# A two-layer PEER kernel: fetches of the aside tokens spread wider, and every eighth low part given to GpSimd

### Which function is being tuned?

```python
def peer_ffn(x, w_query, sub_keys, u_tab, v_tab):
    ...
        # per token: 8 heads x 16 experts out of 128 x 128
        gate = jax.nn.softmax(best, axis=-1)
        u = u_tab[idx]
        h = jax.nn.gelu(jnp.einsum('bthkd,btd->bthk', u, xi).astype(jnp.float32), approximate=False)
        w = (gate * h).astype(xi.dtype)
        return jnp.einsum('bthk,bthkd->btd', w, v_tab[idx])
```

### Which lines change?

- `FOUND` goes from 4 to 5 buffers for fetched rows; GpSimd issues the first five `v` row fetches as soon as the picks are placed, ahead of the wait for the hidden values set aside.
- The 64 mixes are placed at `v` slabs 5 to 118, one in 115/64 slabs, before 10 to 108, one in 25/16. The merge goes from slab 115 to 122.
- `middle` gets a third buffer (`MID`), and its two parts are made one slab earlier.
- The small product that makes a mix's weight moves from VectorE to ScalarE (`weigh`).
- The low part of `v` slabs 18, 26, ..., 106 (12 a layer) is made by GpSimd. It stands in GpSimd's list behind the two fetches that follow the last mix placed at least four slabs ahead (`LOW_BEHIND`).

Two hunks that only add the semaphore `weighed` to lists of names are left out.

```diff
@@ -181,7 +181,7 @@
...
         for i in range(NK):
-            add_slab(k, k.dram["peer_v"][l, i].unsqueeze(1), 1, D, k.lo_dve, (0, SKEW))
+            add_slab(k, k.dram["peer_v"][l, i].unsqueeze(1), 1, D, k.lo_pool if i in POOL_LOWS else k.lo_dve, (0, SKEW))
         if l == 0:
@@ -1276,7 +1276,8 @@
...
 STAGED = 8
-FOUND = 4
+FOUND = 5
+MID = 3
 GROUPS = TD // GROUP
@@ -1294,8 +1295,10 @@
...
 V_BANK = (4, 5, 6, 7, 3, 2, 0, 1)
-PICK_AT = {10 + n * 25 // 16: n for n in range(PICKS)}
-MERGE_AT = 115
+PICK_AT = {5 + n * 115 // 64: n for n in range(PICKS)}
+MERGE_AT = 122
+POOL_LOWS = range(18, 114, 8)
+LOW_BEHIND = {max(n for p, n in PICK_AT.items() if p <= v - 4): v for v in POOL_LOWS}
 PAIR_AT = {slab_of(g): (g, g + 1) for g in range(0, GROUPS, 2)}
@@ -1340,7 +1343,7 @@
...
         gate_16 = k.sb(ctx, "pe_gate_16", [P, TD], F16)
-        middle = k.sb(ctx, "pe_middle", [P, 2, 2, TD], F32R)
+        middle = k.sb(ctx, "pe_middle", [P, MID, 2, TD], F32R)
         count = k.sb(ctx, "pe_count", [P, NK], I32)
@@ -1531,13 +1534,13 @@
...
                     cols = hi[:, (v0 + v) % RING, c * P:(c + 1) * P]
-                    pe.matmul(k.bank[V_BANK[c]][:, 0:2 * TD], cols, middle[:, v % 2].rearrange("p s t -> p (s t)"),
+                    pe.matmul(k.bank[V_BANK[c]][:, 0:2 * TD], cols, middle[:, v % MID].rearrange("p s t -> p (s t)"),
                               start=(v == 0), stop=False, skip_group_check=True)
...
                     return pe.matmul(low_sum(c), lo[:, (v0 + v) % RING, SKEW + c * P:SKEW + (c + 1) * P],
-                                     middle[:, v % 2, 0], start=False, stop=(v == NK - 1), skip_group_check=True)
+                                     middle[:, v % MID, 0], start=False, stop=(v == NK - 1), skip_group_check=True)
 
@@ -1601,12 +1604,21 @@
...
             def _(pool):
+                def fetch(n):
+
+                    pool.indirect_dma_start(found[:, n % FOUND], None, v_rows,
+                                            bass.IndirectOffsetOnAxis(ap=picks[:, 0, n:n + 1], axis=0),
+                                            element_offset=l * NK * NK * D)\
+                        .then_inc(picked[n % FOUND].sem, 16)
+
                 pool.memset(keys, 0.0).then_inc(zeroed.sem, 1)
...
                 pool.wait_ge(placed.sem, placed.at(16 * ASIDE))
+                for n in range(FOUND):
+                    fetch(n)
                 for x in range(2):
@@ -1615,10 +1627,10 @@
...
                         .then_inc(picked[n % FOUND].sem, 16)
-                    pool.indirect_dma_start(found[:, n % FOUND], None, v_rows,
-                                            bass.IndirectOffsetOnAxis(ap=picks[:, 0, n:n + 1], axis=0),
-                                            element_offset=l * NK * NK * D)\
-                        .then_inc(picked[n % FOUND].sem, 16)
+                    if n >= FOUND:
+                        fetch(n)
+                        if n - FOUND in LOW_BEHIND:
+                            split_lo(k, pool, v0 + LOW_BEHIND[n - FOUND])
                 pool.wait_ge(mixed.sem, mixed.at(PICKS))
@@ -1682,9 +1694,15 @@
...
                         act.wait_ge(gated.sem, gated_before(v))
-                    if v >= 2:
-                        act.wait_ge(k.eaten, v0 + v - 1)
-                    act.activation(middle[:, v % 2, 0], hidden[:, v], ACT.Copy).then_inc(m_hi.sem, 1)
+                    if v >= MID:
+                        act.wait_ge(k.eaten, v0 + v - MID + 1)
+                    act.activation(middle[:, v % MID, 0], hidden[:, v], ACT.Copy).then_inc(m_hi.sem, 1)
+
+                def weigh(n):
+
+                    act.wait_ge(picked[n % FOUND].sem, picked[n % FOUND].at(32 * (n // FOUND) + 32))
+                    act.activation(weight[:, n:n + 1], seen[:, n:n + 1], ACT.Copy,
+                                   scale=picks[:, 2, n:n + 1].bitcast(F32)).then_inc(weighed.sem, 1)
 
@@ -1699,10 +1717,12 @@
...
 
-                    if V0 <= n < SLABS - 2:
-                        split_middle(n - V0 + 2)
+                    if V0 <= n < SLABS - MID:
+                        split_middle(n - V0 + MID)
                     if n < SLABS - 1:
                         split_hi(k, act, s0 + n + RING)
+                    if n - V0 in PICK_AT:
+                        weigh(PICK_AT[n - V0])
                     if n == 3 or n == 7:
@@ -1725,8 +1745,8 @@
...
                                 low_gates(g + 2)
-                        if i >= NK - 2:
-                            split_middle(i - NK + 2)
+                        if i >= NK - MID:
+                            split_middle(i - NK + MID)
                 for c in range(KD):
@@ -1845,14 +1865,12 @@
...
                     dve.wait_ge(m_hi.sem, m_hi.at(v + 1))
-                    dve.tensor_tensor(middle[:, v % 2, 1], hidden[:, v], middle[:, v % 2, 0].bitcast(F32), ALU.subtract)\
+                    dve.tensor_tensor(middle[:, v % MID, 1], hidden[:, v], middle[:, v % MID, 0].bitcast(F32), ALU.subtract)\
                         .then_inc(m_lo.sem, 1)
...
 
-                    dve.wait_ge(picked[n % FOUND].sem, picked[n % FOUND].at(32 * (n // FOUND) + 32))
-                    ordered([dve.tensor_tensor(weight[:, n:n + 1], seen[:, n:n + 1], picks[:, 2, n:n + 1].bitcast(F32),
-                                               ALU.mult)])
+                    dve.wait_ge(weighed.sem, weighed.at(n + 1))
                     if n == 0:
@@ -1900,12 +1918,12 @@
...
                         split_lo(k, dve, u0 + i + RING)
-                    if i >= NK - 2:
-                        split_middle(i - NK + 2)
+                    if i >= NK - MID:
+                        split_middle(i - NK + MID)
                 for v in range(NK):
-                    if v + 2 < NK:
-                        split_middle(v + 2)
-                    if v < NK - 2:
+                    if v + MID < NK:
+                        split_middle(v + MID)
+                    if v < NK - 2 and v + RING not in POOL_LOWS:
                         split_lo(k, dve, v0 + v + RING)
@@ -1927,8 +1945,9 @@
...
         x.advance(8 * NK // STAGED)
-    for x in picked:
-        x.advance(32 * PICKS // FOUND)
+    for r, x in enumerate(picked):
+        x.advance(32 * len(range(r, PICKS, FOUND)))
+    weighed.advance(PICKS)
     for x in (bent, m_hi, m_lo):
...
     gated.advance(NK - LEAD - 1)
```

More of the change, by code:

```diff
@@ L1325, in peer @@
              "ranked", "turned", "equal", "hotted", "lowered", "summed", "spread", "applied", "bent", "gated", "m_hi", "m_lo", "folded",
-             "placed", "mixed", "added", "merged", "halved", "joined", "returned")
+             "placed", "weighed", "mixed", "added", "merged", "halved", "joined", "returned")
     (q_act, q_dve, zeroed, keyed, scored, s_act, s_dve, counted, raised, powered, ranked, turned, equal, hotted,
-     lowered, summed, spread, applied, bent, gated, m_hi, m_lo, folded, placed, mixed, added, merged, halved, joined,
+     lowered, summed, spread, applied, bent, gated, m_hi, m_lo, folded, placed, weighed, mixed, added, merged, halved, joined,
      returned) = (k.sig(f"pg_{x}" if x in BOTH else f"pe_{x}") for x in names)
```

### Where does the old version spend its time?

The page is one execution under the profiler, slowest core; times in us unless marked ns, Lnnn a source line. Parts: engine busy times, 40 slices in busy tenths (PEclk is TensorE's granted clock), DMA queues, the critical chain, the costliest instruction groups (busy, mean ns, idle before and its releaser), DMA issues. The chain is left out here.

```text
span 2096.6 us, 37782 instructions
## 1 busy us (share of the span) xinstructions
PE 2047.1 (98%) x13979; PEld 1892.5 (90%) x13979; DVE 1622.0 (77%) x3108; ACT 1229.3 (59%) x2579; POOL 1065.6 (51%) x604
## 2 busy tenths in 40 slices
PE   9899999999999999999999999999999999999999
PEld 8789998888999999877998888899999988997888
DVE  7658986677699998666698677769999878557776
ACT  6555577777555555644456777755555555555443
POOL 2217977777577771011697777756777315000000
PEclk9999999999999999999999999999999999999999
DMA  5145665555799998553565555569999856335554
GB/s 171 57 155 168 203 196 182 181 181 182 252 354 352 360 363 272 155 161 122 166 199 178 187 180 189 183 211 345 365 358 364 310 172 219 102 120 172 192 191 151
DMA packets 151095, 451.78 MB, mean 215 GB/s; under 512 B 20720, under 2 KB 25584, under 8 KB 150912
## 3 DMA queue, kind: packets, MB, share of 16 engines
q1 hardware_dynamic: 127936, 381.64, 54.6%
q0 software_dynamic: 22688, 67.72, 8.8%
q10 hardware_dynamic: 288, 0.01, 0.0%
HBM read 439.14 MB, written 9.44 MB: 214 GB/s over the span
## 5 line engine op out<-in xcount | busy, mean ns | idle before, releaser
L250 ACT ACTIVATE hi<-raw 128x1024 fp32r<-128x1024 f32 (+2 forms) x705 | 737.8, 1047 | 384.1 <-PE bank L1499 103.0
L259 POOL TENSOR_TENSOR lo<-raw,hi 128x1024 fp32r<-128x1024 f32 x256 | 619.0, 2429 | 198.1 <-ACT hi L250 196.2
L259 DVE TENSOR_TENSOR lo<-raw,hi 128x1024 fp32r<-128x1024 f32 (+2 forms) x449 | 543.2, 1213 | 178.5 <-ACT hi L250 177.3
L1534 PE MATMUL bank<-pe_middle,hi 128*128 128x384 f32 x2048 | 415.5, 344 | 11.0 <-DVE pe_middle L1848 10.3
L1534 PEld LDWEIGHTS bank<-pe_middle,hi 128*128 128x128 f32 x2048 | 348.1, 189 | 19.7 <-DVE pe_middle L1848 19.1
L1488 PE MATMUL bank<-xx,hi 128*128 128x512 f32 x1176 | 302.3, 396 | 0.0
L1499 PEld LDWEIGHTS bank<-xx,lo 128*128 128x128 f32 x2048 | 270.4, 189 | 13.6
L1499 PE MATMUL bank<-xx,lo 128*128 128x256 f32 x2048 | 281.4, 280 | 0.0
L1539 PE MATMUL bank<-pe_middle,lo 128*128 128x192 f32 x2048 | 266.8, 271 | 0.0
L1539 PEld LDWEIGHTS bank<-pe_middle,lo 128*128 128x128 f32 x2048 | 265.7, 191 | 0.0
L1615 POOL DMA_INDIRECT pe_seen<-pe_aside,pe_picks x128 | 203.2, 1587 | 117.9 <-DVE pe_sums_aside L1861 59.3
(11 more groups left out here) (431 smaller groups left out, 3403.1 us busy)
## 6 DMA issues: line engine op xcount, KB each, us to landing
raw<-in_peer_u SPq DMA_DIRECT2D x256, 512.0 KB, 3.5
raw<-in_peer_v SPq DMA_DIRECT2D x256, 512.0 KB, 5.8
raw<-in_w_gate_up SPq DMA_DIRECT2D x44, 512.0 KB, 4.1
raw<-in_w_in SPq DMA_DIRECT2D x34, 512.0 KB, 4.4
raw<-in_gla_w_in SPq DMA_DIRECT2D x24, 512.0 KB, 4.5
raw<-in_w_down SPq DMA_DIRECT2D x22, 512.0 KB, 3.6
raw<-in_w_query SPq DMA_DIRECT2D x16, 512.0 KB, 3.5
pe_aside<-pe_stage SPq DMA_DIRECT2D x32, 256.0 KB, 4.3
```

The lines of the kernel that those rows point to most:

```text
L250: act.activation(k.hi[:, n % RING, at_hi:at_hi + x * e], k.raw[:, n % RAW, 0:x * e], ACT.Copy).then_inc(k.hi_done, 1)
L259: eng.tensor_tensor(k.lo[:, n % RING, at_lo:at_lo + x * e], k.raw[:, n % RAW, 0:x * e], k.hi[:, n % RING, at_hi:at_hi + x * e].bitcast(F32 ...
L1534: pe.matmul(k.bank[V_BANK[c]][:, 0:2 * TD], cols, middle[:, v % 2].rearrange("p s t -> p (s t)"), start=(v == 0), stop=False, skip_group_c ...
```

### What were the times without the change?

| | |
|---|---|
| time, median (range) | 2096.22 us (2093.57 to 2097.07) |
| span of the profiled execution | 2096.6 us |
| TensorE busy, matmul | 2047.1 us (98%) |
| VectorE busy | 1622.0 us (77%) |
| ScalarE busy | 1229.3 us (59%) |
| GpSimd busy | 1065.6 us (51%) |
| idle before matmul L1534, of it for `pe_middle` from VectorE | 11.0 us, 10.3 us |
| GpSimd, low part of one `u` slab (L259) | 2.43 us, 256 of them |
| the `v` stretches | about 544 to 849 us, and up to 1700 us in the second layer |
| in them, 30 us at a time (600 to 780 us) | VectorE busy 28.2 to 28.9 us, DMA share 0.94 to 0.98 |

### What did the forecast say?

The prediction took TensorE's 2.30 us a slab as the limit, bounding the gain by some 10 us a layer. Its sum was 2096 - 12 + 18 = 2102 us, with a range of 2084 to 2117.

### What happened to the run time?

Change in run time: +2.6%.

The kernel after takes 2151.64 us (median of 4 runs, 2149.06 to 2155.55), beside 2096.64 us before: a ratio of 1.0265, 95% interval 1.0249 to 1.0281, so 55 us slower. The profiled execution spans 2153.8 us.

The account below looks back on a forecast made before the run.

Parts of the forecast that it names:

- both terms of its sum: Second-weight stretch, both layers: 12 us gained from ended waits, 18 us lost to TensorE standing for GpSimd's low parts.
- 14 stands of 1.3 us, 18 us: Both PEER layers: TensorE stands 1.3 us for each of seven low parts a layer exactly four slabs behind their mix.
- the chain of mix, two fetches and subtraction: GpSimd's list: mix ends 708.77, fetches 712.39, subtraction 715.1 us; low part wanted at 713.0; stand 1.9 or 1.0 us.
- Those taken as safe: GpSimd's low parts five slabs behind their mix, five of twelve a layer: 0.4 us to spare, so no stand.
- The gain: 12 us forecast: Second-weight stretch: ended waits for the middle and a few more, put at 6 us a layer, 12 us in all.
- 10 us a layer: Steady second-weight stretch: about 3.4 us in 100 lost, some 10 us a layer, taken as the bound of the gain.
- The visible wait for the middle: TensorE waiting for VectorE's part of the middle, 4.8 us a layer, the visible part of the loss.
- The strongest way to the other side: GpSimd's fetches get short, stands shrink to 0.3 us, 4 us in all, giving 2088 us; faster by over 0.2%: 0.34.

### Why was the prediction wrong?

**Main cause.** The change makes the kernel 55 us slower (2151.6 against 2096.6 us) because TensorE stands idle for the low parts (the second half of a `v` slab's split) that GpSimd makes: 54.4 us of such stands, and 23.7 us more on the same 4096 matmuls, since the granted clock falls in the long stands and in some of the short ones. With those low parts back on VectorE the kernel took 2074.5 us; 77 us lie between, and 54.4 + 23.7 = 78. The rest of the change gives 22 us. The direction of the forecast (2102 us) and its mechanism, a low part late behind a mix and two fetches, were right; both terms of its sum were too small.

**The step that failed: 14 stands of 1.3 us, 18 us.** It went wrong in three ways.

- *The size of one.* Read from the timeline before, the chain of mix, two fetches and subtraction gave 1.9 us with a slow fetch and 1.0 us with two fast ones, and the prediction took 1.3 us. The stands of 2 us measured 1.8 to 2.4 us. The chain let the two fetches begin when the mix ends. Of the 14 low parts four slabs behind their mix only four began so, one of them with fetches of 2.28 and 1.36 us and a stand of 2.11 us. In the other ten GpSimd came to the two fetches 0.3 us after earlier ones: it was behind in its list. Slab 26's took only 0.95 and 1.27 us, and TensorE stood 2.33 us.
- *Those taken as safe.* The low parts five slabs behind their mix were given 0.4 us to spare and no price. Of the five in the first layer, one showed no stand, two 0.18 us, one 2.17 us; and the first, slab 18, stood 4.68 us, for GpSimd was still behind from the start of the stretch (two fetches of 2.56 us each shortly ahead of it). Two of the seven four behind, slabs 66 and 82, stood 4.64 and 5.13 us. The eleven stands of the first layer add up to 27.8 us; seven at 1.3 us are 9.1 us. A slack of 0.4 us in a list that is worked in order holds only if the list isn't behind.
- *The clock.* No price was set on it. In a stand of 4.6 us the granted clock went from 1.00 to 0.50 (1.2 in place of 2.4 GHz), and the eight low matmuls behind took 2.02 in place of 1.03 us. With 16 useless matmuls ahead of the wait in nine of the twelve slabs the kernel took 2136.1 us, 16 us less (the intervals of the two just touch), and the useful ones 684.3 us in place of 701.0 us; part of that comes from fewer long stands. The Trainium skill says this in "TensorE: Matmul & The Clock Gate", under "What's actually happening": a gate passes half of the pulses when TensorE has been idle, all when it has been busy. The trace agrees, with a granted clock of 0.50 behind the stand and 1.00 before it.

**Why GpSimd was late.** What stood in front of the low part was the larger share. With the low part ahead of the two fetches the stands fell from 54.4 to 10.0 us, and the kernel took 2093.8 us; with the low part at least eight slabs behind its mix they were 5.6 us, and it took 2095.3 us.

The two long stands of slabs 66 and 82 stand behind unusually long fetches: two of 3.70 us in a row ahead of slab 66, and 3.36, 2.29 and 3.71 us ahead of slab 82. The kernel before has no fetch over 2.00 us. These long ones don't come from the low parts: without any on GpSimd 37 fetches in the two stretches are over 2.1 us, the longest 3.72 us. They come with the product that makes a mix's weight, moved to ScalarE: with it alone back on VectorE the longest is 2.00 us. And the kernel before with only the low parts on GpSimd has no stand for them over 2.21 us. So these long stands are probably the work of two parts of the change together. That is argued: the whole change with only the product put back was not run, and why the fetches get longer stays open.

VectorE is held up as well. Beside GpSimd's subtraction, VectorE's split took 3.19 us in place of 1.22, and its subtraction of 192 columns 2.49 in place of 0.36 us. The Trainium skill gives a rule for it in "SBUF — State Buffer", under "SBUF: two separate sides": of a VectorE operation with two SBUF inputs and a GpSimd operation that reads SBUF, the later is blocked until the first ends. The trace agrees in the blocking: the 2.49 us began 0.3 us after GpSimd's subtraction and ended 0.2 us after it. With the low parts alone added to the kernel before, one of VectorE's was held in the same way for 3.14 us though its row begins 0.5 us before GpSimd's (GpSimd's spans are rough). There the waits for VectorE's part of the middle rose from 10.3 to 28.1 us, and the kernel took 2149.1 us.

**A cost that the prediction didn't have.** Even with few stands, these low parts don't pay: the three kernels with the low part earlier in the list took 2094 to 2095 us, 20 us more than with them on VectorE. In their profiled executions 15 to 21 us of it are seen at TensorE: 10 to 14 us of remaining idle time, for GpSimd's low part and VectorE's part of the middle, and 4 to 9 us more on the same matmuls. What makes the rest late is open. ScalarE waited 51 to 59 us for slab loads in the first layer, against 24 us. With half of each fetched row left out that fell to 8.5 us and the time to 2083.1 us, so the load of the DMA engines has a part in it. But the wait alone is no measure of the loss: a kernel with no low part on GpSimd waited 70.4 us for slab loads there and took 2073.0 us. That a raw buffer comes free later when GpSimd splits it (2.43 against 1.22 us) is argued, not shown.

**The gain: 12 us forecast, 22 us measured.** The prediction had bounded it by 10 us a layer, from 42 slabs where 43.5 would fit in 100 us, and then took 6. Without the low parts on GpSimd the two stretches take 295.2 us each in place of 307.0 and 305.4 us: all of the bound came, with 2 us more. The visible wait for the middle, 10.3 us in both layers, was taken as the measure of what could be ended. With two middle buffers again it took 2085.7 us, with the old spread 2078.1 us, with the product on VectorE 2073.0 us: the third middle buffer gives about 11 us, the spread some 4 us that are not clear of the noise, the product nothing.

**The strongest way to the other side** was that GpSimd's fetches get short beside a less busy VectorE and the stands shrink to 0.3 us. They didn't: the longest fetch went from 2.00 to 3.71 us. Taking the splits off VectorE was not needed at all: without that, TensorE already was the limit.

### What carries over to other kernels?

Work that is moved to an engine with time to spare must be looked at by its place in that engine's list: what stands before it, when that can start, and what the list does when it is already behind; that GpSimd was busy for only 22 of 30 us says nothing of a slack of 0.4 us. Price a stand on TensorE with its own length and with the matmuls behind it, which can run at half the clock. A move that is worth nothing in time can still change another engine: look at the lengths of its instructions after it. When a change has several parts, time it without the riskiest one: here that gave 1.1% where the whole lost 2.6%, and the part that takes splits off VectorE served nothing, since without it TensorE waited for VectorE no more than 0.9 us.

### What was not expected of the hardware?

- A stand of 4.6 to 5.1 us on TensorE costs some 2.2 us more behind it (low matmuls 2.02 against 1.03 us, and the next high ones 2.7 to 2.8 against 1.59 us). So do some stands of about 2 us, and others don't. With matmuls of no use ahead of the wait the whole took 11 to 16 us less, part of it from fewer long stands.
- VectorE's subtraction of 0.36 us lasted 2.49 us, and one of 1.22 us lasted 3.19 us, beside one of 2.4 us on GpSimd.
- One issue of the same indirect DMA held GpSimd for anything from 0.94 to 3.72 us, and those over 2.1 us go with a small product moved from VectorE to ScalarE: 37 of 248 with it on ScalarE, none of 247 with it on VectorE.
